# Running the up phases of the first two token groups of an MLP ahead of their down phases

**Profile.** One profiled execution on the slowest core, in us unless ns is written; L12 is line 12 of the kernel. 1 busy time (PEld: TensorE's weight loads), 2 busy tenths in 40 slices (PEclk: granted clock), 3 DMA queues, 4 the chain that ended last, 5 costly groups with the idle time before them and its releaser, 6 DMA issues.

```text
span 1296.4 us, 17913 instructions; the slowest of 8 cores (1276.7 to 1296.4 us)
## 1 busy us (share of the span) xinstructions
PE 919.5 (71%) x7278; PEld 619.1 (48%) x7358; DVE 437.2 (34%) x982; ACT 375.9 (29%) x885; POOL 170.1 (13%) x257
## 2 busy tenths in 40 slices
PE   0005554887877877878647579798988979797977
PEld 0004443555555554555336147373836555564745
DVE  0002346455555455554522023231313232222322
ACT  0003211444444444453322022222313131313221
POOL 3020832123222231121120000000000000000000
PEclk9999855888789888888779589899897989798989
DMA  6477125213545311110169610101001010100000
GB/s 124 85 120 94 54 63 164 78 50 82 109 87 130 82 50 50 50 55 28 58 161 167 111 65 1 65 1 39 28 17 50 17 49 14 52 1 33 1 33 9
DMA packets 50265, 81.96 MB, mean 63 GB/s; under 512 B 13651, under 2 KB 30679, under 8 KB 50166
## 3 DMA queue, kind: packets, MB, share of 16 engines
q0 software_dynamic: 23488, 26.36, 13.6%
q1 hardware_dynamic: 26694, 54.45, 13.2%
HBM read 84.95 MB, written 22.58 MB: 83 GB/s over the span
## 4 chain that ended last, share of the span: by engine, by line
PE 48%; DVE 14%; DMA 11%; ACT 11%; POOL 10%; issue 4%; another core or an unknown queue 1%; POOLq 0%; DVEq 0%; ACTq 0%; SPq 0%
PE B L1165 18%; PE B L1150 18%; DMA w_in_sb<-w_in 4%; DMA w_dn_sb<-w_down 4%; PE B L630 4%; PE B L641 2%; ACT hj L967 2%; PE B L1003 2%; ACT Dt L767 2%; POOL Dm L773 2%; DVE zt L710 1%; POOL Wa L468 1%; DVE arena L933 1%; POOL og L679 1%; ACT junk L1130 1%
## 5 line engine op out<-in xcount | busy, mean ns | idle before, releaser
L1165 PE MATMUL B<-w_dn_sb,aT 128*128 128x512 bf16 x1062 | 239.8, 385 | 39.0 <-DMA w_dn_sb<-w_down 22.1
L1150 PE MATMUL B<-xn2T,arena 128*128 128x256 bf16 (+1 forms) x1728 | 199.0, 283 | 12.4 <-DVE xn2T L1139 12.4
L1150 PEld LDWEIGHTS B<-xn2T,arena 128*128 128x128 bf16 x1728 | 171.3, 104 | 40.1 <-DVE xn2T L1139 14.8
L1165 PEld LDWEIGHTS B<-w_dn_sb,aT 128*128 128x128 bf16 x1088 | 106.2, 99 | 170.6 <-DMA w_dn_sb<-w_down 26.7
L1157 DVE TENSOR_TENSOR aT<-rr 128x512 bf16<-128x512 f32 (+1 forms) x144 | 95.5, 663 | 176.9 <-ACT rr L1155 176.9
L1155 ACT ACTIVATE rr<-B 128x512 f32<-128x512 f32 (+1 forms) x144 | 82.6, 573 | 205.2 <-PE B L1150 201.8
L1003 PE MATMUL B<-w_out_sb,mixT 128*128 128x512 bf16 x271 | 99.2, 547 | 38.6 <-DVE mixT L998 36.0
L630 PE MATMUL B<-xnT,w_in_sb 128*128 128x128 bf16 x1632 | 108.0, 229 | 5.8 <-DVE xnT L461 5.0
L630 PEld LDWEIGHTS B<-xnT,w_in_sb 128*128 128x128 bf16 x1632 | 101.5, 103 | 3.4 <-ACT utile L647 1.3
L1169 DVE TENSOR_TENSOR xf<-xf,B 128x512 f32<-128x512 f32 x34 | 23.4, 688 | 224.8 <-PE B L1165 224.8
L1173 ACT ACTIVATE junk<-xf 128x1024 bf16<-128x1024 f32 x17 | 18.0, 1056 | 266.2 <-DVE xf L1169 266.2
(11 more groups left out here) (232 smaller groups left out, 1119.7 us busy)
## 6 DMA issues: line engine op xcount, KB each, us to landing
x2s<-xr SPq DMA_DIRECT2D x17, 512.0 KB, 2.9
xf<-x2s SPq DMA_DIRECT2D x17, 512.0 KB, 4.3
xt<-xp SPq DMA_DIRECT2D x16, 512.0 KB, 4.2
xr<-xp SPq DMA_DIRECT2D x16, 512.0 KB, 4.0
w_dn_sb<-w_down POOLq DMA_DIRECT2D x8, 1024.0 KB, 52.3
yp<-xf SPq DMA_DIRECT2D x16, 512.0 KB, 2.9
arena<-w_up POOLq DMA_DIRECT2D x6, 1024.0 KB, 9.4
w_in_sb<-w_in POOLq DMA_DIRECT2D x8, 642.0 KB, 6.9
```

What stands on the lines that cost most here:

```text
L1150: P(lambda: nc.tensor.matmul(B[bank][:, hf * 256:hf * 256 + ntok], lhsT=wup(f // 4)[:, k, (f % 4) * 128:(f % 4 + 1) * 128], rhs=xn2T[gs][: ...
L1165: P(lambda: nc.tensor.matmul(B[db + half][:, :], lhsT=aT[gs][:, f, ti * 128:(ti + 1) * 128], rhs=w_dn_sb[:, f, half * 512:(half + 1) * 512 ...
```

**Old kernel.**

| what | value |
|---|---|
| time, median of 3 runs | 1296.84 us (lowest 1296.02) |
| the profiled execution: time / span | 1297.5 / 1296.4 us |
| spans of the 8 cores | 1276.7 to 1296.4 us |
| granted TensorE clock of the cores, mean | 0.865 to 0.872 of full speed |
| TensorE matmul busy | 919.5 us (71% of the span) |
| VectorE / ScalarE / GpSimd busy | 437.2 / 375.9 / 170.1 us |
| chain that ended last | PE 48%, DVE 14%, DMA 11%, ACT 11%, POOL 10%, issue 4% |

**Computes.**

```python
D_MODEL = 1024; SEQ = 2048; D_FF = 4 * D_MODEL

def channel_mixer(x, g, w_up, w_down):
    a = jnp.square(jax.nn.relu(jnp.einsum('btd,df->btf', rmsnorm(x, g), w_up)))
    return jnp.einsum('btf,fd->btd', a, w_down)

def block(x, ...):
    ...
    x = x + mixer_output(pool_out, h, o, head_gain, w_out, x.dtype)
    x = x + channel_mixer(x, norm2, w_up, w_down)
...
y_prompt = rmsnorm(xp[:, N_META:], norm_f)
y_sample = rmsnorm(xs, norm_f)
```

**Modification.** The function for one MLP group is split into ffn_up and ffn_down. The first two groups are issued as up, up, down, down; all later groups as up and down in turn. Loads of x take a free slot of the five whenever one is returned at the end of a tile's down phase. The mixer's scheduling constant PE_RATE goes from 1100 to 1400.

```diff
--- before.py
+++ after.py
@@ -21,7 +21,7 @@
 SCHED = 'list'
 JUNK_EVERY = 12
 OPLOG = None
-PE_RATE = 1100.0
+PE_RATE = 1400.0
 BETA = 0.0
 
 
@@ -1101,29 +1101,28 @@
                 groups = [[2 * g, 2 * g + 1] for g in range(8)] + [[SP]]
                 tiles_in_order = [t for g in groups for t in g]
 
-                def load_x2(n):
-                    i = tiles_in_order[n]
-                    s = n % NXF
-                    tk.dma('sp', lambda: nc.sync.dma_start(out=xf[s][:], in_=x2s[128 * i:128 * i + 128, :]), [x2key(i)], ['xf%d' % s], 'xf%d' % s)
-
-                NPRE = 3
-                for n in range(NPRE):
-                    load_x2(n)
-                nload = [NPRE]
+                slot_of = {}
+                free_slots = list(range(NXF))
+                load_queue = list(tiles_in_order)
+
+                def prefetch():
+                    while free_slots and load_queue:
+                        i = load_queue.pop(0)
+                        s = free_slots.pop(0)
+                        slot_of[i] = s
+                        tk.dma('sp', lambda: nc.sync.dma_start(out=xf[s][:], in_=x2s[128 * i:128 * i + 128, :]), [x2key(i)], ['xf%d' % s], 'xf%d' % s)
+
+                prefetch()
                 tcount = [0]
                 evc = [0]
 
-                def ffn_group(gi, tl):
+                def ffn_up(gi, tl):
                     gs = gi % 2
                     ntok = 128 * len(tl)
                     xTk = 'xn2T%d' % gs
-                    slots = []
                     for ti, i in enumerate(tl):
                         n = tcount[0]; tcount[0] += 1
-                        s = n % NXF
-                        slots.append(s)
-                        if nload[0] < NT:
-                            load_x2(nload[0]); nload[0] += 1
+                        s = slot_of[i]
                         s2 = n % 2
                         sk = 'st2_%d' % s2
                         xkey = 'xf%d' % s
@@ -1156,8 +1155,12 @@
                                                        func=AF.Relu), R=[bkey], W=[rk_])
                         V(lambda: nc.vector.tensor_tensor(out=aT[gs][:, 2 * fp:2 * fp + 2, 0:ntok], in0=r_[:, :, 0:ntok], in1=r_[:, :, 0:ntok],
                                                           op=ALU.mult), R=[rk_], W=[ak])
+
+                def ffn_down(gi, tl):
+                    gs = gi % 2
+                    ak = 'aT%d' % gs
                     for ti, i in enumerate(tl):
-                        s = slots[ti]
+                        s = slot_of[i]
                         xkey = 'xf%d' % s
                         db = 4 + 2 * (ti % 2)
                         for half in range(2):
@@ -1179,9 +1182,13 @@
                             tk.dma('sp', lambda: nc.sync.dma_start(out=ys[:, :], in_=xf[s][0:64, :]), [xkey], ['ys'], 'yst%d' % s)
                         else:
                             tk.dma('sp', lambda: nc.sync.dma_start(out=yp[128 * i:128 * i + 128, :], in_=xf[s][:]), [xkey], ['yp%d' % i], 'yst%d' % s)
-
-                for gi, tl in enumerate(groups):
-                    ffn_group(gi, tl)
+                        free_slots.append(s)
+                        prefetch()
+
+                ffn_up(0, groups[0]); ffn_up(1, groups[1]); ffn_down(0, groups[0]); ffn_down(1, groups[1])
+                for gi in range(2, len(groups)):
+                    ffn_up(gi, groups[gi])
+                    ffn_down(gi, groups[gi])
 
 
                 pass
```

**After the run.** Faster: a run takes 3.3% less time than it did.

The changed kernel takes 1253.59 us (median of 10 runs) where the kernel before takes 1296.83 us (median of 10 runs): a ratio of 0.9668, 95% interval 0.9653 to 0.9683, or 43 us less. The spans of the eight cores went from 1276.7 to 1296.4 us before to 1235.3 to 1250.9 us after; the mean granted clock of the cores went from 0.865 to 0.872 up to 0.876 to 0.886. The profiled execution of the changed kernel took 1251.92 us; its slowest core is core 5, where before it was core 2. After the change L1149 is the line of the up matmuls and L1168 that of the down matmuls.

The account below looks back on a forecast made before the run. The prediction took TensorE to be waiting for w_down at the seam between mixer and MLP. From 1296.8 us it took off 33 for the filled wait and 0 for PE_RATE, giving 1264 us, range 1246 to 1281.

Parts of the forecast that it names:

- the filled wait for w_down: Seam of mixer and MLP: second up phase fills TensorE's wait, both down phases end about 797 instead of 829.9, 33 us saved.
- The sizes inside the wait: Seam: normalization 8.0 us, second up phase from about 711 to 741 or 742, then two down phases of 27.6 us each.
- their gap of some 10 us: Later MLP groups: up and down still alternate, so some 10 us in front of each up phase stays.
- the term for PE_RATE: Mixer: instructions reordered by its list scheduler may give or cost some microseconds; taken as 0, perhaps 10 either way.
- The feared reverse case: Mixer: engines lined up badly, some 4 us for each of 16 prompt tiles, 64 in all, about 1328 us; slower 0.03.

**Why the prediction was right, and where it was off.**

The forecast was 1264 us, faster by over 2%; measured were 1253.59 us. The direction and the main mechanism held, and one term was sized wrong.

**The main cause, the filled wait for w_down, was read rightly.** In the changed kernel the part behind the barrier, the MLP, is 30.2 us shorter, of 43 in all. Before, TensorE finished the first group's up matmuls at 702.2 us and then waited for w_down, whose last block came at 736.40; the first down phase, 27.6 us of work, ended only at 760.1. The forecast was that the second group's up phase would run inside that wait and that both down phases would follow without a stop, 33 us in all. With the new order of the MLP's phases alone, and the old scheduling rate, the kernel took 1263.42 us, a ratio of 0.9748 (0.9705 to 0.9791), and the part behind the barrier was 30.7 us shorter on the mean of the eight cores (632.7 to 602.0). The wait in the first down phase before, block by block (start us, us, engine line operation, idle before and its releaser):

```profile
704.09 1.67 PE L1165 MATMUL B<-w_dn_sb,aT 128*128 128x512 bf16 x7 [1.91 <-DVE aT L1157]
707.77 1.04 PE L1165 MATMUL B<-w_dn_sb,aT 128*128 128x512 bf16 x4 [2.02 <-DMA w_dn_sb<-w_down]
713.69 1.89 PE L1165 MATMUL B<-w_dn_sb,aT 128*128 128x512 bf16 x4 [4.88 <-DMA w_dn_sb<-w_down]
720.66 1.89 PE L1165 MATMUL B<-w_dn_sb,aT 128*128 128x512 bf16 x4 [5.08 <-DMA w_dn_sb<-w_down]
726.50 1.89 PE L1165 MATMUL B<-w_dn_sb,aT 128*128 128x512 bf16 x4 [3.95 <-DMA w_dn_sb<-w_down]
731.46 1.89 PE L1165 MATMUL B<-w_dn_sb,aT 128*128 128x512 bf16 x4 [3.07 <-DMA w_dn_sb<-w_down]
```

The forecast of 33 us was read from core 2, whose first down phase, 56.0 us long, was the longest of the eight; their mean is 52.7 us, enough for the difference to 30.7. That 1264 meets 1263.42 to within a microsecond is partly luck: the kernel before, run beside it, took 1294.6 us, 2 less than the 1296.8 from which the forecast started, and the saving was 31 us, 2 less than forecast.

**That it is the wait, and not the pairing as such, was shown in two ways.** In the old order, but with seven of the eight w_down blocks neither loaded nor used, the MLP was 24.7 us shorter (one run, 1271.65 us). With the pair moved to the second and third group, where no weights are awaited, the MLP was only 6.7 us shorter and the kernel took 1289.78 us. Most of the 6.7 us is what a pair saves in the stops between phases, some 5 us by the chain of waits: neither down phase waits 1.8 us any more for the last results of its own up phase to leave PSUM, and from the end of one up phase to the next there are 8.65 us instead of 10.3 from down to up. The forecast's 33 us contained this without naming it.

**The sizes inside the wait were right.** The forecast had 8.0 us of normalization, 30 us of up matmuls and, with all of w_down landed, twice 27.6 us of down matmuls. The trace after shows 7.9 us (692.45 to 700.39), 29.76 us and 55.27 us for both; the last block of w_down landed near 722 us, before the down phases began at 730.14. It was also right that the later groups keep their gap of some 10 us, despite the word pipelining: 10.3 us in the trace after.

**Off was the term for PE_RATE.** The forecast said that the mixer's instructions, put in a new order by the changed scheduling constant PE_RATE, may give or cost some microseconds, and took 0, with 10 us either way; the row it went by, TensorE busy for 77 of 100 us, gives neither number. With that constant alone changed the kernel took 1284.62 us, a ratio of 0.9908 (0.9877 to 0.9939), and the mixer was 12.5 us shorter (539.2 to 526.7). That the time of 1253.59 us came out 10 us below the forecast is about this term.

**Why the constant pays is shown in part.** At the new rate the scheduler puts the next tile's transposes ahead of the w_out matmuls, where TensorE had stood idle for mixT, and it places 109 filling matmuls, whose result is not used, in the mixer instead of 81. The theory that the order alone gives the gain fell: with the new order and 82 filling matmuls the kernel took 1299.61 us, no better than before. With the old order and 107 filling matmuls it took 1292.58 us. Over ten steady tiles of the mixer on core 0 the order is worth 0.6 to 0.9 us per tile, and a tile in which TensorE's clock falls behind the wait for the tile Pt is 1.3 to 1.5 us longer. The clock fell in 4 of the ten tiles before, in none with the constant alone, in 9 with the new order and few filling matmuls, and in 5 with the old order and many; only with both do the ten tiles fall from 273.1 to 258.5 us. The end of the mixer, behind these tiles, took 6.4 us longer with the new constant, a part of the change that was not followed further. What stays open is whether the number or the places of the filling matmuls keep the clock.

The feared reverse case, a mixer that the new rate lines up some 64 us worse, didn't come.

**What to carry to other kernels.**

When an engine waits at a phase boundary for weights that can't be loaded earlier, look for the next independent work that needs only what has already landed, and issue it there; its price can be read from the trace as the shorter of the wait and that work, plus the stops between phases that fall away. A change of order elsewhere in the program, even by a constant of a scheduler, is a change of its own, and deserves its own run. When an order moves idle time, look at whether the clock falls in the new place before counting the gain.

**What the runs showed of the hardware.**

TensorE's clock fell after waits of about 2 us in the mixer, not only after long ones: with the new scheduling constant and few filling matmuls, behind a wait of 2.10 us for the tile Pt, with other waits of 1.83 and 1.66 us in the tile ahead, 32 matmuls took 2.86 us instead of 1.95, at a granted clock of 0.66 on the mean of that stretch. With the scheduling constant alone changed, a wait of 0.82 us at the same place left the clock at 1.00. The length of that one wait doesn't decide it. A wait of 1.79 us left the 32 matmuls at 1.95 us with the constant alone, with a filling matmul just ahead of it, and at 3.00 us with few filling matmuls, with none ahead. In the latter kernel a wait of 1.33 us was enough for 3.17 us in one tile, while on another core one of 2.24 us left 1.95 us. What else decides is not shown. The Trainium skill ("TensorE: Matmul & The Clock Gate", Part 1) names 1.2 and 2.4 GHz as the clock's two levels and says that "the default state is throttled, and activity releases the throttle"; the traces agree as to the levels, with 4 down matmuls in 1.89 us at a granted clock of 0.50 behind each of four waits for w_down, 4 in 1.04 us at 1.00 behind an earlier wait of 2.02 us, and 128 in 27.8 us when nothing is awaited.

The last blocks of w_down released TensorE at 726.50, 731.46 and 736.40 us in the kernel before, 4.96 and 4.94 us apart; the blocks ahead of them, at 713.69, 720.66 and 726.50 us, were 7.0 and 5.8 us apart. A block is 1 MB in bf16 and 2 MB in the fp32 that is read. The Trainium skill ("DMA: Bandwidth & Descriptors", Anatomy of one DMA, SWDGE path) fits a transfer issued by GpSimd with 2.0 us and 436 GB/s; 2.1 MB at that rate would be an estimate of 4.8 us. The trace agrees for the last blocks, if the fp32 bytes are counted and the 2.0 us overlap with the block ahead; the earlier blocks were slower, and no run varied the type, so it is not shown that the fp32 side sets the time.
